# Norm weight and bias loads in another form, and the first retention projections among the last attention head's values

**Profiler page.** How to read it: one execution, slowest core, us unless ns; L and a number is a source line. 1 busy time by engine, 2 the same in 40 slices (tenths; PEclk the granted TensorE clock), 3 DMA queues, 4 the chain that set the end, 5 groups by cost and what they waited for, 6 DMA issues and landing times.

```text
span 1672.2 us, 26398 instructions; the slowest of 8 cores (1630.2 to 1672.2 us)
## 1 busy us (share of the span) xinstructions
PE 1450.6 (87%) x8809; PEld 775.5 (46%) x8917; DVE 819.4 (49%) x1548; ACT 596.7 (36%) x1320; POOL 267.0 (16%) x332
## 2 busy tenths in 40 slices
PE   4968997879528699998999998999999999999775
PEld 2435554545424454444555554554444444454332
DVE  2114445676524255555343436555645654655555
ACT  4535554445301346666312214421121022013443
POOL 2100003142232134554100001100000000000000
PEclk9989998999758789999999999999999999999999
DMA  9852232331550224110822024534998887670111
GB/s 218 136 93 100 79 92 56 69 64 41 97 108 31 79 49 106 33 43 19 165 51 51 1 53 143 113 65 72 163 173 150 169 178 118 161 185 22 55 63 64
DMA packets 63767, 155.84 MB, mean 93 GB/s; under 512 B 14098, under 2 KB 39371, under 8 KB 58644
## 3 DMA queue, kind: packets, MB, share of 16 engines
q0 software_dynamic: 10544, 43.52, 17.1%
q1 hardware_dynamic: 51556, 66.63, 14.1%
q10 hardware_dynamic: 1536, 43.99, 11.6%
HBM read 176.63 MB, written 67.36 MB: 146 GB/s over the span
## 4 chain that ended last, share of the span: by engine, by line
PE 65%; DVE 9%; DMA 9%; issue 8%; ACT 3%; ACTq 2%; SPq 2%; POOL 1%; DVEq 0%; POOLq 0%
PE psum L290 58%; DMA xt<-x 4%; ACTq L267 2%; DVE sc L1350 2%; DMA ml<-lscr 1%; DVE xb L1598 1%; PE psum L685 1%; DVE si L1636 1%; ACT jk L1257 1%; SPq L1893 1%; DVE pT L1371 1%; PE psum L812 1%; DMA lscr<-stT 1%; DVE smq L1420 1%; DMA xr<-x 1%
## 5 line engine op out<-in xcount | busy, mean ns | idle before, releaser
L290 PE MATMUL psum<-h2T,wm 128*128 128x411 bf16 (+1 forms) x1280 | 230.6, 342 | 14.5 <-DVE rT L1607 14.4
L290 PE MATMUL psum<-wm,rT 128*128 128x512 bf16 (+1 forms) x1062 | 237.3, 380 | 1.4
L1598 DVE TENSOR_TENSOR xb<-psum,xb 128x512 f32<-128x512 f32 (+1 forms) x272 | 185.8, 690 | 44.3 <-DVE xb L1598 27.6
L290 PE MATMUL psum<-wr,hT 128*128 128x512 bf16 x741 | 178.8, 388 | 3.4 <-issue 1.3
L290 PEld LDWEIGHTS psum<-h2T,wm 128*128 128x128 bf16 x1280 | 125.1, 98 | 117.2 <-issue 22.9
L1607 DVE TENSOR_TENSOR rT<-psum,rl 128x411 bf16<-128x411 f32 (+1 forms) x160 | 91.9, 585 | 156.7 <-ACT rl L1241 156.7
L290 PEld LDWEIGHTS psum<-wm,rT 128*128 128x128 bf16 (+1 forms) x1088 | 104.5, 97 | 126.9 <-issue 4.5
L290 PE MATMUL psum<-hT,wqk 128*128 128x512 bf16 x611 | 150.1, 388 | 5.2 <-ACT q0T L1078 2.8
L1241 ACT ACTIVATE rl<-psum 128x411 f32<-128x411 f32 (+1 forms) x160 | 79.8, 513 | 160.9 <-PE psum L290 142.0
L290 PE MATMUL psum<-hT,t1w 128*128 128x411 bf16 (+1 forms) x640 | 119.2, 339 | 0.0
L290 PE MATMUL psum<-wv,hT 128*128 128x512 bf16 (+2 forms) x417 | 97.0, 385 | 15.0 <-ACT v__72 L1082 14.0
(11 more groups left out here) (208 smaller groups left out, 1963.7 us busy)
## 6 DMA issues: line engine op xcount, KB each, us to landing
ks<-ck ACTq DMA_DIRECT2D x16, 1023.5 KB, 35.2
vs<-cv ACTq DMA_DIRECT2D x16, 1023.5 KB, 29.5
wm<-w_up POOLq DMA_DIRECT2D x8, 1024.0 KB, 36.9
wm<-w_dn POOLq DMA_DIRECT2D x8, 1024.0 KB, 33.9
y<-xb SPq DMA_DIRECT2D x16, 512.0 KB, 2.6
kt<-rk SPq DMA_DIRECT2D x17, 432.0 KB, 3.3
xr<-x SPq DMA_DIRECT2D x14, 512.0 KB, 3.8
wr<-w_ret POOLq DMA_DIRECT2D x6, 1024.0 KB, 16.5
```

The lines of the kernel that those rows point to most:

```text
L290: ins = T.matmul(out, lhsT=l, rhs=r, start=(i == 0), stop=(i == n - 1))
L1598: V.tensor_tensor(out=xv, in0=ps[0:rows, bank_of["dn", j, t, hf], :], in1=xv, op=ALU.add).then_inc(*dve_dn("dadd", j, t, hf))
```

**Timings so far.**

- measured, 3 runs: 1836.51 us median, 1673.68 to 1842.38
- profiled execution's own time: 1673.2 us
- its span, slowest core (4): 1672.2 us
- spans of the 8 cores: 1630.2 to 1672.2 us
- PE, DVE, ACT, POOL busy: 87%, 49%, 36%, 16%
- chain that ended last, by engine: PE 65%, DVE 9%, DMA 9%, issue 8%, ACT 3%

**Computes.**

```python
h = rms_norm(x, ln1)
rq, rk, rv, rg, aq, ak, av, gr, ga = jnp.split(h @ w_in_l, split_idx, axis=-1)
# retention: 8 heads, chunks of 128 tokens, a state carried from chunk to chunk
rq = rotary(rq...); rk = rotary(rk...) * RET_DK ** -0.5
ro, new_ret = retention_scan(rq, rk, rv, zeros, lg)         # sample: one chunk on the given state
ret_out = retention_readout(ro, rg, gn_g)                   # norm of each head, times silu(gate)
# attention: 3 groups (windows 128, 512, 2048; dilations 1, 4, 16) of 4 heads,
# each query sees 128 keys, with a bias by distance from rel_bias
for g in range(3):
    o, lse, kb, vb = dilated_attn_prompt(aq[:, :, g], ak[:, :, g], av[:, :, g], dil, nk, bias)
alpha = softmax(stack(lses), axis=0)                        # merge of the groups, per token and head
att_out = sum(alpha[..., None] * stack(outs), axis=0)
mixed = sigmoid(gr) * (ret_out @ w_rb) + sigmoid(ga) * (att_out @ w_ab)
x = x + mixed @ w_o
x = x + square(relu(rms_norm(x, ln2) @ w_u)) @ w_d
x = x + sigmoid(x @ w_pg) * (ple @ w_pl)
```

**Change tried.**

- The norm weight is loaded as one row of 4 KB and spread over the partitions by two TensorE matmuls with ones, where a load of 512 KB wrote all partitions.
- The bias table is no longer written skewed to DRAM (2.3 MB); each bias load reads overlapping rows of the short table, in turned order, and VectorE reads it backwards.
- Query and key projections of the first two retention chunks (j = 0, 1), their rotary work and adds stand at steps 80, 82, 85 and 87; in the chunks these two projections are made two chunks ahead, the other four one ahead as before. The buffers of that stage are laid out anew.
- The retention weights 2 to 5 are loaded after the last head's merge weights have come (step 84), the mask after the last head's values.
- In the attention steps, the turned probabilities stand ahead of the scores on TensorE and VectorE.
- The sample's values take one batch element to a chunk over four chunks, not two over two; the row of the new token is loaded without waiting for the rest, which leaves that row out. The sample's chunk is seventh, not fifth.

```diff
     def dve_scores(u):
-                                         in1=bias[g][:, 256 - nk:256].unsqueeze(1)...
+                                         in1=bias[g][:, 0:nk][:, ::-1].unsqueeze(1)...
     def sp_bias(g, h):
-        sp.wait_ge(*at("tsk"))
-        src = tskew[4 * g + h, 127:127 + 128 * 382].rearrange("(c n) -> c n", n=382)[:, 0:256]
+        sp.wait_ge(*at("tvo"))
+        src = bass.AP(tensor=tvec.tensor, offset=383 * (4 * g + h), ap=[[1, 128], [1, 256]])
     def sp_program():
+        Y.dma_start(out=grow, in_=ln1g[0:1, 0:512]).then_inc(*c_gt("gr", by=16))
+        Y.dma_start(out=grow2, in_=ln1g[0:1, 512:1024]).then_inc(*c_gt("gr", by=16))
-        Y.dma_start(out=gt1, in_=ln1g[0:1, :].broadcast_to([128, D])).then_inc(*c_gt("gt", by=16))
...
-            if t == 14:
-                sp.wait_ge(*at("tvo"))
-                Y.dma_start(out=tskew.rearrange("u (c n) -> u c n", n=383),
-                            in_=tvec[:, :].unsqueeze(1).broadcast_to([12, 128, 383])).then_inc(*c_ts("tsk", by=16))
...
-            if s == 80:
-                sp.wait_ge(*at("pt", 49))
-                Y.dma_start(out=mask, in_=mk_d[...]).then_inc(*c_mk("mk", by=16))
+            if s == 75:
                 sp.wait_ge(*at("g", *qk_item(79)))
                 Y.dma_start(out=kt, in_=rk_d[SEQ[0], :, :]).then_inc(*kt_in("kt", SEQ[0], by=16))
+            if s == 83:
+                sp.wait_ge(*at("rope", 0, 1))
+                Y.dma_start(out=kt, in_=rk_d[SEQ[1], :, :]).then_inc(*kt_in("kt", SEQ[1], by=16))
+        sp.wait_ge(*at("av", 3, 3))
+        Y.dma_start(out=mask, in_=mk_d[...]).then_inc(*c_mk("mk", by=16))
     def sp_new_values(b):
         for g in range(3):
-            Y.dma_start(out=bufs[g], in_=cv[g][b, 0:WINS[g]:DILS[g], :]).then_inc(*land[g]("vrest", g, b, by=16))
-        for g in range(3):
-            sp.wait_ge(*at("vrest", g, b))
+            Y.dma_start(out=bufs[g][1:128, :], in_=cv[g][b, DILS[g]:WINS[g]:DILS[g], :]).then_inc(*land[g]("vrest", g, b, by=16))
             sp.wait_ge(*at("kvo", "smV", g))
             Y.dma_start(out=bufs[g][0:1, :], in_=vs[g][b, WINS[g] - 1:WINS[g], :]).then_inc(*land[g]("vrow", g, b, by=16))
     def pool_program():
-            if s == 78:
-                pool.wait_ge(*at("sco", 79))
+            if s in EARLY:
+                c, j = EARLY[s]
+                pool_ret_add(c, c, j)
+            if s == 84:
+                pool.wait_ge(*at("wsi", 3))
                 for j in range(2, 6):
                     load_ret(j)
+    EARLY = {80: (0, 0), 82: (0, 1), 85: (1, 0), 87: (1, 1)}
-    SEQ = [0, 1, 2, 3, 16] + list(range(4, 16))
+    SEQ = [0, 1, 2, 3, 4, 5, 16] + list(range(6, 16))
     def pe_program():
+        for i in range(2):
+            b = gbank(("gt", i), ("gt", i))
+            T.matmul(bank(b), lhsT=ones, rhs=(grow, grow2)[i], start=True, stop=True).then_inc(*pe_gemm("gtp", i))
...
         for s in range(NIT):
-            if s + 2 < NU:
-                pe_scores(s + 2)
             h, x_ = value_step(s)
             if h is not None and x_ < 16:
                 pe_turn(h, x_)
+            if s + 2 < NU:
+                pe_scores(s + 2)
...
+            if s in EARLY:
+                pe_ret_gemm(*EARLY[s])
         for i in range(-1, NCH):
...
+            m = SEQ[i + 2] if 0 <= i < NCH - 2 else None
             if n is not None:
-                pe_ret_gemm(n, 0)
+                pe_ret_gemm(n, 2)
             elif c is not None:
                 pe_ret_scores(c, i)
-                pe_ret_gemm(n, 1)
+                pe_ret_gemm(n, 3)
                 pe_ret_update(c, i)
-                pe_ret_gemm(n, 2)
+                pe_ret_gemm(n, 4)
                 pe_ret_out(c, i)
-                pe_ret_gemm(n, 3)
+                pe_ret_gemm(n, 5)
                 pe_ret_back(p, i - 1)
-                pe_ret_gemm(n, 4)
-                if n != 16:
-                    pe_ret_turn(n, i + 1)
-                pe_ret_gemm(n, 5)
-            if 0 <= i < 2:
-                pe_new_values(2 * i)
-                pe_new_values(2 * i + 1)
+                pe_ret_gemm(m, 0)
+                pe_ret_turn(n, i + 1)
+                pe_ret_gemm(m, 1)
+            if 0 <= i < 4:
+                pe_new_values(i)
```

More of the change, by code:

```diff
@@ L144, in build_once @@
     tvec = dscr("tvec", [12, 383])
-    tskew = dscr("tskew", [12, 128 * 383])
     lscr = dscr("lscr", [4, 64, 128])
@@ L207, in build_once @@
     attT = view("attT", OA, 4 * NT, BF16).rearrange("p (k n) -> p k n", k=4)
-    c_cf, c_cb, c_rb, c_ohg, c_ohs, c_gt, c_tv, c_ts = [
-        board.line("c_" + n) for n in ("cf", "cb", "rb", "ohg", "ohs", "gt", "tv", "ts")]
+    c_cf, c_cb, c_rb, c_ohg, c_ohs, c_gt, c_tv = [
+        board.line("c_" + n) for n in ("cf", "cb", "rb", "ohg", "ohs", "gt", "tv")]
     x_in = sigs("x_in", 7)
@@ L298, in build_once @@
     hb = views("hb", OSC, 1024, BF16, 2)
+    ones = view("ones", OB, 128, F32, 1)
+    grow = view("grow", OB + 512, 512, F32, 1)
+    grow2 = view("grow2", OSC + 4096, 512, F32, 1)
     st0 = [sm[:, 4 * i:4 * i + 4] for i in range(4)]
@@ L354, in build_once @@
     ee = sm[:, 200:248]
-    pT_s = view("pT_s", OB, 48, F32)
+    pT_s = view("pT_s", OB + 2048, 48, F32)
     NU = 80
@@ L461, in build_once @@
     wr = [view("wr%d" % j, OWR[j], 4096, BF16).rearrange("p (k n) -> p k n", k=8) for j in range(6)]
+    rt_first = views("rtf", OSC, 1024, F32, 2)
     rt = views("rt", OW, 1024, F32, 2)
     qkT = views("qkT", OW + 8192, 1024, BF16, 2)
-    qkr = views("qkr", OW + 12288, 1024, BF16, 2)
+    mask = view("mk_sb", OW + 12288, 1024, F32).rearrange("p (e a n) -> p e a n", e=2, a=4)
     kt = view("kt", OWA + 8192, 864, F32)
[L466 to L473, removed]
+    gs = [view("gs%d" % i, OP_ + (22528, 0, 4096)[i], 1024, F32) for i in range(3)]
+    ro = views("ro", OP_ + 8192, 1024, BF16, 2)
+    qkr = views("qkr", OP_ + 12288, 1024, BF16, 2)
+    rv = views("vr", OP_ + 16384, 1024, BF16, 2)
+    S32 = view("S32", OP_ + 20480, 512, F32)
+    raw = views("raw", OP_ + 26624, 1024, F32, 2)
+    mT = views("mT", OP_ + 34816, 512, BF16, 3)
+    Sb = views("Sb", OP_ + 37888, 512, BF16, 2)
     assert OP_ + 39936 <= OSS
@@ L839, in turn_x @@
             i.then_inc(*pe_tr("tr", t))
+        pe.wait_ge(*at("ones"))
+        pe.wait_ge(*at("gr"))
+        for i in range(2):
+            b = gbank(("gt", i), ("gt", i))
+            T.matmul(bank(b), lhsT=ones, rhs=(grow, grow2)[i], start=True, stop=True).then_inc(*pe_gemm("gtp", i))
         pe.wait_ge(*at("cf"))
@@ L882, in pe_program @@
                 ins.then_inc(*pe_mix("smp_t"))
+                pe_ret_turn(n, 0)
             if n is not None:
-                pe_ret_gemm(n, 0)
+                pe_ret_gemm(n, 2)
             if i == -1:
@@ L891, in pe_program @@
             if c == 16:
-                pe_new_turn()
+                pe_new_update(0, i)
+                pe_new_update(1, i)
             elif c is not None:
@@ L907, in pe_program @@
             elif c is not None:
+                pe_ret_update(c, i)
+            if n is not None:
+                pe_ret_gemm(n, 4)
+            if c is not None and c != 16:
                 pe_ret_out(c, i)
             if n is not None:
-                pe_ret_gemm(n, 3)
+                pe_ret_gemm(n, 5)
             if c == 16:
@@ L914, in pe_program @@
                 pe_ret_back(p, i - 1)
-            if n is not None:
-                pe_ret_gemm(n, 4)
-                if n != 16:
-                    pe_ret_turn(n, i + 1)
-                pe_ret_gemm(n, 5)
-            if 0 <= i < 2:
-                pe_new_values(2 * i)
-                pe_new_values(2 * i + 1)
+            if m is not None:
+                pe_ret_gemm(m, 0)
+            if n == 16:
+                pe_new_turn()
+            elif n is not None and i >= 0:
+                pe_ret_turn(n, i + 1)
+            if m is not None:
+                pe_ret_gemm(m, 1)
+            if 0 <= i < 4:
+                pe_new_values(i)
         e8 = 0
@@ L1136, in tables @@
             A.copy(out=gcol, in_=ps[:, bank_of["gc", ], 0:8]).then_inc(*act_ev("gc"))
+        for i in range(2):
+            act.wait_ge(*at("gtp", i))
+            A.copy(out=gt1[:, 512 * i:512 * (i + 1)], in_=bank(bank_of["gt", i])).then_inc(*act_ev("gt", i))
         square(0)
@@ L1175, in act_program @@
             p = SEQ[i - 1] if i >= 1 else None
+            if i == -1:
+                act.wait_ge(*at("qkTp", n))
+                A.copy(out=qkT[0], in_=bankbf(3)).then_inc(*act_mix("qkTe", n))
             if p is not None:
                 act_ret_apply(p, i - 1)
-            if c == 16:
-                act.wait_ge(*at("qsTp"))
-                A.copy(out=qsT, in_=bank(3)).then_inc(*act_mix("qsTe"))
             if n is not None:
                 act_ret_v(n, i + 1, 2)
+                act_ret_v(n, i + 1, 3)
+                act_ret_gate(n, i + 1, 4)
             if c is not None and c != 16:
@@ L1185, in act_program @@
```

(91 more changed lines are left out.)

**Predicted.** The prediction took TensorE to bound the kernel after 700 us, with gains only in three holes before: 15 + 14 + 10 + 10 = 49 us off 1673.2 us, or 1624 us. It predicted 1622 us, between 1598 and 1646 us.

**After the run.** New time over old: 1.0748, so slower.

| | before | after |
|---|---|---|
| undisturbed executions, us | 1667.26, 1673.68 | 1792.05, 1796.44, 1797.69 |
| ratio to before | | 1.0748 (95%: 1.0683 to 1.0812) |
| span of the profiled core, us | 1672.2 | 1791.0 |
| spans of the 8 cores, us | 1630.2 to 1672.2 | 1766.2 to 1791.0 |

The change makes the kernel 7.5% slower.

A forecast was written before the change was run, and what follows sets the result against it.

The forecast's parts named there:

- the sample's value rows would save 10 us: Sample's value rows, where TensorE waits 12.3 us in two chunks: one batch element per chunk, no wait between loads, saves 10 us.
- the x loads would come sooner: Normalization of x: dropping the 2.3 MB bias store and the norm weight's broadcast load wins 15 us of a 16.3 us wait.
- the weight loads put behind the merge's round trip would give back 14 us: End of attention: with weight loads behind the last head's softmax-merge round trip through DRAM, 14 of 17 us come back.
- four projections moved among the last values would save 10 us more: End of attention: four projections moved into waiting time save 7 us, and perhaps 3 us of rotary latency before the first chunk.
- nothing behind retention would move: After 700 us: the kernel is bound by TensorE and the change leaves that work alone; no gain counted there.
- The rival named: Late weight loads for projections and a lower clock behind give back all gains plus 5 us: 1678 us; no separate chance given.
- the forecast sum of 49 us: Holes before 700 us: 15 normalization, 14 round trip, 10 projections and rotary latency, 10 value rows, off the profiled 1673.2 us.

**Why the prediction was wrong.**

The main cause: the sample's key and value loads were shortened from 128 rows to 127, and a load of 127 rows moved at a DMA share of 0.07 of 16 engines, 24 GB/s, about 10 us for 254 KB. With those loads cut into 112 and 15 rows, or put back to 128 with their wait, the changed kernel took 1625 to 1634 us in place of 1792 to 1798; put alone into the kernel before, they took it from about 1674 to 1839.8 us.

How 2 KB rows could cost some 165 us is read from the queue. SyncE issues nearly all the small loads in order. The issue of the new token's row, behind a load of 127, held its queue for 13 to 38 us with the keys and for 4 to 11 us with the values. The round trip of the softmax merge's weights through DRAM stands on the same queue, and so do the three value loads of each batch element. Against the same kernel with the loads cut into 112 and 15 rows (below: with the loads cut), attention, where the key rows are issued, lost 75.8 us (449.9 and 374.0) and retention, where the value rows are, 87.6 us (349.0 and 261.4). No run puts back the keys or the values alone, and why the issue of a single row is held for so long stays open.

Point by point:

- **That the sample's value rows would save 10 us, with one batch element to a chunk and no wait between the rest and the new row: the step that failed.** It looked at the wait taken away and put the cost of a load of 127 rows, and of the row queued behind it, at nothing; for the key loads, which got the same edit, it had no term at all. It was the reverse: TensorE's 12.3 us of waiting for value rows became 74.2 us, and the issues of the key rows hold 11% of the chain that ended last. With the loads cut, the wait for value rows is gone, as forecast. But so it is with the old 128 rows and their wait put back, and the two ratios to before overlap (0.9689 to 0.9745, and 0.9714 to 0.9783). So dropping the wait shows no gain of its own; what is gained comes from one batch element to a chunk or from the stages moved around it, which no run separates.
- **That the x loads would come sooner without the 2.3 MB store of the skewed bias table and the broadcast load of the norm weight, 15 us: right.** ScalarE's wait of 16.3 us for x is gone, and with the loads cut the first scores start at 113.3 us where they started at 132.2 (18.9 us), in the change itself at 112.2 us. As forecast, cores 0 and 6 lacked this hole: their first scores stood at 116.1 and 114.4 us before, and gain 3 us or less.
- **That the weight loads put behind the merge's round trip would give back 14 us: right in size.** With the loads cut the last round trip runs from 418.75 to 440.2 us, 21.5 us where it was 36.6, and the four weight loads are issued only behind it. No run moves the weight loads alone, so that they are the reason is read from their order in the trace. In the change itself the trip took 32.8 us, with one row's issue of 14 us in it.
- **That four projections moved among the last values would save 10 us more: not shown.** They did move, and with the loads cut attention is still 14.6 us shorter, about what the round trip gave. But retention, which lost these projections (6.9 us) and the wait for value rows (12.3 us), is only 9.5 us shorter; there are new waits, 4.6 us for the masked keys and 11.8 us for chunk outputs, where one of 3.9 us was. No run separates these.
- **That nothing behind retention would move: right.** From the first gate projection to the end the slowest core took 880.5 us before, 879.9 after, 880.8 with the loads cut. The other cores take less, down to 862.4 us before.
- **The rival named was the wrong one.** Late weights and a lower clock in the stages behind were feared. With the loads cut no wait for a retention weight stands among TensorE's waits, and from the first gate projection on the granted clock was 0.98 before, after and with the loads cut. The clock did fall between, to 0.68 from 520 to 620 us (a mean between its two levels, 0.5 and 1.0), but there TensorE waited and was busy for 62 of the 100 us; with the loads cut it was 0.95 there.

Without the 127-row loads the forecast sum of 49 us measures 42.7 us on the slowest cores (1672.2 to 1629.5 us): 18.9 in the normalization, 14.6 in attention, 9.5 in retention, and 0.3 lost behind. That it comes so near is in part luck, for the 10 us of the projections are not seen and the normalization gave 4 us more than forecast. The median of the eight cores gains 33 us.

**What to carry to other kernels.**

Leaving one row out of a load is no saving if the rest no longer divides over the DMA engines: here 127 rows moved one behind the other, while 128 rows, or 112 and 15, did not. Look at the row count before you change it, and cut the load into a part that divides well and a small rest. A slow DMA on an in-order queue is paid by whatever is issued behind it, so look at the issue times of that queue (long ones on tiny transfers) as well as at the waits for the load itself. And a low DMA share beside a long DMA wait, as 0.07 beside 74.2 us here, is a reason to ask how many engines the load runs on before blaming contention.

**What the runs showed that was not expected.**

- A 2 KB load's issue took 13 to 45 us on SyncE where it stood behind a load of 127 key rows, and mostly 4 to 11 us behind 127 value rows; behind loads of 112 and 15 rows it took 0.6 to 1.5 us and 0.25 us. The queue itself was held, not only the data late.
- In that state the time goes by the pieces of the load: behind 254 KB of values (rows of 2 KB) the queue was held for about 10.0 us at the second and third row, behind 254 KB of keys (four pieces of 512 B to a row) for 13.3 us and more.
- It was worst where retention weights were loading: 37.84 us in the changed kernel, beside a DMA share of 0.80, and 45.35 us with the new loads alone in the kernel before.
